# A decoder layer on one core: the samples' window values issued by SyncE ahead of three-part bias tables, and the prompt's scores after a unit's values

**Profiler page.** The page is one execution under the profiler, slowest core; times in us unless marked ns, Lnnn a source line. Parts: engine busy times, 40 slices in busy tenths (PEclk is TensorE's granted clock), DMA queues, the critical chain, the costliest instruction groups (busy, mean ns, idle before and its releaser), DMA issues. The chain is left out here.

```text
span 3284.9 us, 41198 instructions
## 1 busy us (share of the span) xinstructions
PE 2616.2 (80%) x16047; PEld 2072.5 (63%) x16047; DVE 1348.7 (41%) x2196; ACT 953.5 (29%) x1279; POOL 727.1 (22%) x546
## 2 busy tenths in 40 slices
PE   8896488869957778649844569999898996999970
PEld 8864345549935667649833458888645544777750
DVE  1131355545437443520177511111132204888858
ACT  1100165542231111120244121111000114777740
POOL 2230044342211111242244121111000151110004
PEclk9898589989976787779956679999897898999985
DMA  4454500021100000021000121111213006999973
GB/s 125 110 166 71 135 1 1 1 80 45 34 26 34 1 1 1 4 87 48 21 1 1 55 106 48 38 48 38 80 32 138 0 0 265 398 393 401 395 295 141
DMA packets 82477, 317.51 MB, mean 97 GB/s; under 512 B 14414, under 2 KB 32478, under 8 KB 61654
## 3 DMA queue, kind: packets, MB, share of 16 engines
q1 hardware_dynamic: 56198, 255.78, 21.9%
q10 hardware_dynamic: 17552, 34.47, 3.4%
q0 software_dynamic: 8608, 25.65, 2.2%
HBM read 281.50 MB, written 38.55 MB: 97 GB/s over the span
## 5 line engine op out<-in xcount | busy, mean ns | idle before, releaser
L2284 DVE TENSOR_TENSOR ex_low<-ex_raw,ex_high 128x2048 fp32r<-128x2048 f32 x138 | 308.3, 2284 | 140.3 <-ACT ex_high L2280 139.6
L2280 ACT ACTIVATE ex_high<-ex_raw 128x2048 fp32r<-128x2048 f32 x138 | 256.3, 1910 | 25.9 <-ACT o L2474 15.4
L171 PE MATMUL ps<-mg_high,mg_wg 128*128 128x344 f32 x576 | 191.0, 332 | 41.4 <-POOL mg_wg L1854 41.4
L1007 POOL TENSOR_SCALAR np_z<-np_z,np_sm 128x640 f32<-128x640 f32 (+12 forms) x128 | 128.3, 1018 | 324.6 <-DVE np_sm L978 324.6
L173 PE MATMUL ps<-mg_low,mg_wg 128*128 128x344 f32 x576 | 184.4, 320 | 0.0
L172 PE MATMUL ps<-mg_high,mg_wg 128*128 128x344 f32 x576 | 184.4, 320 | 0.0
L1872 PE MATMUL ps<-o,mg_wb 128*128 128x344 f32 x576 | 170.4, 452 | 0.0
L171 PE MATMUL ps<-hx_high,hgp_w 128*128 128x344 f32 x384 | 123.7, 322 | 42.0 <-DVE hx_low L163 42.0
L2295 PE MATMUL ps<-ex_high,ex_xh 128*128 128x512 f32 x368 | 150.2, 408 | 8.4 <-DVE ex_xl L2518 8.4
L2296 PE MATMUL ps<-ex_high,ex_xl 128*128 128x512 f32 x368 | 147.1, 400 | 0.0
L2297 PE MATMUL ps<-ex_low,ex_xh 128*128 128x512 f32 x368 | 146.9, 399 | 0.0
(11 more groups left out here) (516 smaller groups left out, 6264.0 us busy)
## 6 DMA issues: line engine op xcount, KB each, us to landing
ex_raw<-in_w_eg SPq DMA_DIRECT2D x46, 1024.0 KB, 7.1
ex_raw<-in_w_eu SPq DMA_DIRECT2D x46, 1024.0 KB, 9.5
ex_raw<-in_w_ed SPq DMA_DIRECT2D x46, 1024.0 KB, 9.6
mg_raw<-in_w_mg SPq DMA_DIRECT2D x24, 512.0 KB, 3.6
scratch_s_rows<-o ACTq DMA_DIRECT2D x23, 512.0 KB, 8.9
dnp_w<-in_w_dn SPq DMA_DIRECT2D x16, 512.0 KB, 3.6
hgp_w<-in_w_hg SPq DMA_DIRECT2D x16, 512.0 KB, 3.5
ns_pg<-in_cache ACTq DMA_DIRECT2D x32, 192.0 KB, 2.8
```

The costliest lines, as they stand in the source:

```text
L171: pe.matmul(out, w[:, 0, k, :], x.high[:, k, tokens], start=first, stop=False)
L1007: o = pool.tensor_scalar(zz, zz, sm[:, n % SLOTS, x:x + 1], None, ALU.mult)
L2280: act.activation(self.high[:, q], self.raw[:, q], ACT.Copy).then_inc(self.high_done[q], 1)
L2284: eng.tensor_tensor(self.low[:, q], self.raw[:, q], self.high[:, q], ALU.subtract).then_inc(self.low_done[q], 1)
```

**Old kernel.**

| | us |
|---|---|
| median of 3 runs | 3290.88 |
| lowest, highest | 3287.18, 3291.82 |
| the profiled execution, its own time | 3286.61 |
| its span, first to last instruction | 3284.9 |
| TensorE busy | 2616.2 (80%) |
| VectorE busy | 1348.7 (41%) |
| ScalarE busy | 953.5 (29%) |
| GpSimd busy | 727.1 (22%) |
| mean granted TensorE clock | 0.863 of full |

**Computes.**

```python
lg = einsum('bqgjd,bcgd->bgjqc', q, kc) + _head_bias(t[:, None] - cmp_end[None, :], rel_bias)
p_cmp = _masked_softmax(lg, cmp_end[None, :] <= t[:, None])
...
lg = einsum('bqgjd,bgqmd->bgjqm', q, ks) + s_bias
p_sel = _masked_softmax(lg, s_ok[:, :, None])
...
lg = einsum('bqgjd,bkgd->bgjqk', q, kw) + _head_bias(t[:, None] - w_pos[None, :], rel_bias)
p_win = _masked_softmax(lg, w_ok)
...
o = gates[..., 0:1] * o_cmp + gates[..., 1:2] * o_sel + gates[..., 2:3] * o_win
```

**Patch.**

- The eight `vw` loads move from ScalarE to SyncE, ahead of the tables.
- `Tables` is loaded in thirds of the near table's columns, the last third first, then `far`, then the other two: 24 DMAs of 192 KB in rows of 1536 bytes and 8 of 64 KB, each third with a semaphore of its own. VectorE waits for the first third and `far` at i = 0, for the second at i = 3, for the third at i = 6.
- `s_bias` has a head's rows padded to 2080 numbers, and copy r is stored r + 1 numbers further on; the tables' reads then start on multiples of 64 bytes.
- In the prompt's attention TensorE's iteration does `turn(u)`, `values(u - 1)`, then the scores. VectorE's scaling of the selected branch is split by group and placed, with `output`, between the drains of `bias(n)`; `p_sel` counts each half.

```diff
--- before.py
+++ after.py
@@ -46,6 +46,7 @@
 LSEL = 1280
 LWIN = 768
 REP = 16
+LBIAS = LSEL + LWIN + 2 * REP
 NEG = -1e30
 H4 = 4
 LEV = 7
@@ -308,7 +309,8 @@
         act.sem_inc(z_copied, 1)
         self.x.take_high(act, self.stage)
         act.wait_ge(s["biasc"], 1)
-        act.dma_start(c.dram["s_bias"].rearrange("r h l -> h r l"), self.bv[:].unsqueeze(1).to_broadcast([NH, REP, LSEL + LWIN])).then_inc(s["written"], 16)
+        to = c.dram["s_bias"]
+        act.dma_start(bass.AP(to.tensor, to.offset + 1, [[LBIAS, NH], [NH * LBIAS + 1, REP], [1, LSEL + LWIN]]), self.bv[:].unsqueeze(1).to_broadcast([NH, REP, LSEL + LWIN])).then_inc(s["written"], 16)
         act.wait_ge(s["small"], 1)
         act.activation(self.small[:].rearrange("p (n w) -> p n w", n=NW), c.ps[0:96, 4:4 + NW, 0:W], ACT.Copy).then_inc(z_copied, 1)
 
@@ -366,7 +368,7 @@
 
     def biases(self, sp):
         dr, s = self.c.dram, self.s
-        for t, src in ((self.bs, dr["s_bias"][0, :, P - 1:P + PAST]), (self.bw, dr["s_bias"][0, :, LSEL + P - 1:LSEL + P + WIN])):
+        for t, src in ((self.bs, dr["s_bias"][0, :, P:P + PAST + 1]), (self.bw, dr["s_bias"][0, :, LSEL + P:LSEL + P + WIN + 1])):
             sp.dma_start(t[:], src.unsqueeze(0).to_broadcast([NB, *src.shape])).then_inc(s["bias"], 16)
         sp.dma_start(self.own[:], dr["own"]).then_inc(s["bias"], 16)
 
@@ -661,6 +663,8 @@
 
         @block.sync
         def _(sp):
+            for b in range(NB):
+                sp.dma_start(vw[:, b], dr["state_win"][b].rearrange("(n p) f -> p n f", p=P)[:, :, P:2 * P]).then_inc(s["v"], 16)
             tables.load(sp)
 
         @block.vector
@@ -719,8 +723,6 @@
 
         @block.scalar
         def _(act):
-            for b in range(NB):
-                act.dma_start(vw[:, b], dr["state_win"][b].rearrange("(n p) f -> p n f", p=P)[:, :, P:2 * P]).then_inc(s["v"], 16)
             act.wait_ge(s["zc"], 1)
             act.activation(ec[:], Ss[:, CMP[0]:CMP[1]], ACT.Exp, bias=col(NEG_MAX + C), accum_out=col(SUM + C)).then_inc(s["ec"], 1)
             act.wait_ge(s["zw"], 1)
@@ -774,26 +776,39 @@
 
 
 
+
     LM = PAST + P
-    PIECES = 2 * (P // REP)
+    THIRD = LM // 3
+    BLOCKS = THIRD // P
 
     def __init__(self, c, sb):
         self.c, self.sb = c, sb
-        self.here = c.sem("np_tables")
+        self.here = [c.sem(f"np_tables{k}") for k in range(3)]
+        self.far_here = c.sem("np_tables_far")
 
     def allocate(self):
         self.near, self.far = self.sb("near", [P, NH, self.LM]), self.sb("far", [P, NH, P])
 
     def load(self, eng):
-        v, pitch = self.c.dram["s_bias"][0], LSEL + LWIN
-        for a in range(P // REP):
-            part = slice(a * REP, (a + 1) * REP)
-            for t, w, at in ((self.near, self.LM, 0), (self.far, P, LSEL)):
-                first = v.offset + at + P - 1 - a * REP
-                eng.dma_start(t[part], bass.AP(v.tensor, first, [[NH * pitch - 1, REP], [pitch, NH], [1, w]])).then_inc(self.here, 16)
-
-    def wait(self, dve):
-        dve.wait_ge(self.here, 16 * self.PIECES)
+        v = self.c.dram["s_bias"]
+
+        def rows_of_queries(dst, at, w, sem):
+            for a in range(P // REP):
+                first = v.offset + at + P - a * REP
+                eng.dma_start(dst[a * REP:(a + 1) * REP], bass.AP(v.tensor, first, [[NH * LBIAS, REP], [LBIAS, NH], [1, w]])).then_inc(sem, 16)
+
+        for k in range(3):
+            at = self.LM - (k + 1) * self.THIRD
+            rows_of_queries(self.near[:, :, at:at + self.THIRD], at, self.THIRD, self.here[k])
+            if k == 0:
+                rows_of_queries(self.far[:], LSEL, P, self.far_here)
+
+    def wait(self, dve, i):
+
+        if i % self.BLOCKS == 0:
+            dve.wait_ge(self.here[i // self.BLOCKS], 16 * (P // REP))
+        if i == 0:
+            dve.wait_ge(self.far_here, 16 * (P // REP))
 
 
 def spread(parts, among):
@@ -891,7 +906,7 @@
             def turn(n, m):
                 k, grp = turned[n] + m, groups(steps[n][0])[m]
                 if m == 0:
-                    pe.wait_ge(s["p_sel"], n + 1)
+                    pe.wait_ge(s["p_sel"], G * (n + 1))
                     pe.wait_ge(s["p"], n + 1)
                 if k >= 2:
                     pe.wait_ge(s["ptc"], k - 1)
@@ -922,24 +937,24 @@
                     pe.wait_ge(s["vtc"], 1)
                 before = spread(pieces, units) if pieces else [[]] * units
                 for u in range(max(units, 1)):
-                    for m in before[u]:
-                        scores(n, m)
                     if u < units - 1:
                         turn(f, u)
                     if 0 < u < units:
                         values(f, u - 1)
+                    for m in before[u]:
+                        scores(n, m)
 
         @block.vector
         def _(dve):
             link = Link(dve, s["link"])
             dve.wait_ge(s["vt"], 1)
             dve.tensor_copy(vt[:].rearrange("p k (a b) t -> p (k a) (b t)", a=2), ps[:, 2:6, :]).then_inc(s["vtc"], 1)
-            tables.wait(dve)
-
-            def bias(n):
+            def bias(n, between):
                 i, j = steps[n]
                 at = parts(i)
                 m0 = PAST - i * P
+                if j == 0:
+                    tables.wait(dve, i)
                 mx = sm[:, n % SLOTS, 0:12]
                 if n >= SLOTS:
                     dve.wait_ge(s["pt"], turned[n - SLOTS + 1])
@@ -961,6 +976,8 @@
                             o = dve.tensor_tensor_reduce(z[:, n % SLOTS, g, to:to + w], ps[:, (2 * k + g) % RING, col:col + w], t,
                                                          1.0, NEG, ALU.add, ALU.max, mx[:, x:x + 1])
                         o.then_inc(s["drained"], 1)
+                    if m < len(between):
+                        between[m]()
                 dve.wait_ge(s["drained"], G * scored[n + 1])
                 if i >= 4:
                     link(dve.tensor_tensor(mx[:, 2:6], mx[:, 2:6], mx[:, 8:12], ALU.max))
@@ -976,12 +993,12 @@
                 gates = c.gtok[:, i, :].rearrange("p (g j r) -> p j r g", g=G, j=GR)[:, j]
                 by = su.rearrange("p (r g) -> p r g", g=G)
                 dve.tensor_tensor(by, by, gates, ALU.mult).then_inc(s["su"], 1)
+
+            def scale(n, g):
+                a, e = parts(steps[n][0])[SEL]
+                zz, x = z[:, n % SLOTS, g, a:e], 18 + 2 * SEL + g
                 dve.wait_ge(s["su"], n + 1)
-                a, e = parts(i)[SEL]
-                for g in range(G):
-                    zz = z[:, n % SLOTS, g, a:e]
-                    o = dve.tensor_scalar(zz, zz, su[:, 2 * SEL + g:2 * SEL + g + 1], None, ALU.mult)
-                o.then_inc(s["p_sel"], 1)
+                dve.tensor_scalar(zz, zz, sm[:, n % SLOTS, x:x + 1], None, ALU.mult).then_inc(s["p_sel"], 1)
 
             def output(n):
                 i, j = steps[n]
@@ -991,10 +1008,15 @@
             for n in range(N + LAG + 1):
                 if 2 <= n < N + 2:
                     factors(n - 2)
+                later = [lambda g=g: scale(n - 2, g) for g in range(G)] if 2 <= n < N + 2 else []
                 if n > LAG:
-                    output(n - LAG - 1)
+                    later.append(lambda: output(n - LAG - 1))
+                done = 0
                 if n < N:
-                    bias(n)
+                    bias(n, later)
+                    done = len(chunks(steps[n][0]))
+                for act_on in later[done:]:
+                    act_on()
 
         @block.gpsimd
         def _(pool):
@@ -2771,7 +2793,7 @@
 
 OUTS = {"o_y": (T, D), "o_kvT": (P, 6, T), "o_win": (NB, WIN - 1, 2 * P), "o_conv": (P, 12, 3 + 3 * NB),
         "o_dn_p": (P, H4 * P), "o_dn_s": (P, H4 * NB, P), "o_hg_p": (P, H4, P), "o_hg_s": (P, H4 * NB, P)}
-SCRATCH = {"s_gate": ((24, NB), F32), "s_bias": ((REP, NH, LSEL + LWIN), F32), "s_x1": ((T, D), F32),
+SCRATCH = {"s_gate": ((24, NB), F32), "s_bias": ((REP, NH, LBIAS), F32), "s_x1": ((T, D), F32),
            "s_row": (((EB + 2) * P, 1), U32), "s_rows": ((EB * P, D), F32)}
```

**Outcome.** Faster: a run takes 2.8% less time than it did.

| | before | after |
|---|---|---|
| median, us | 3289.03 (4 runs) | 3195.22 (4 runs) |
| lowest, highest | 3285.05, 3291.82 | 3191.93, 3197.22 |
| profiled execution, own time | 3286.61 | 3196.87 |
| its span | 3284.9 | 3195.1 |

The median before counts one run more than the 3290.88 above. The ratio of after to before is 0.9715, 95% interval 0.9698 to 0.9732: 94 us less. I had forecast 3217, 3200 to 3240.

A forecast was written before the change was run, and what follows sets the result against it. Bounds: ScalarE held by its value issues and TensorE by slow value transfers, then TensorE's waits on VectorE's drains. Gains of 43 and 31 us, 74 off 3286.6, gave 3212.6, adjusted to 3217 us; range 3200 to 3240.

The forecast's parts named there:

- Part 1: Finish stage: values first on SyncE free ScalarE; stage ends at 331 instead of 374.4, gain 43 us, ends 33 and 46.
- SyncE's last issue: Finish stage: it ends only when SyncE has issued all 40 DMAs, at 329 to 334.5 with tables at 115 GB/s.
- the 1.5 us to the first byte: Finish stage, values: an allowance from issue to first byte, 1 to 3 us, with no row behind it.
- the price I set on the extra packets: Near table in thirds: three times the packets; 128 more per engine cost at most 3.6 us.
- Rival A: Finish stage: tables cost by number of DMAs, 2.4 us each, not bytes; gain 10 instead of 43, 3250 us; chance 0.07.
- Part 2: Prompt's attention: scores behind values and scaling between drains remove TensorE's waits; gain 31 us, ends 15 and 42.
- The 1.6 us for more waiting on ScalarE: Prompt's attention: deduction from the 32.6 us sum for more waiting on ScalarE's copies, leaving 31 us.
- its busy time unchanged: Prompt's attention: TensorE's drain waits fall from 50.6 to 15 us or less while its busy time stays the same.
- C: Prompt's attention: TensorE's clock rises earlier, so i = 1 runs at the high level; some 10 us, 3207 us; chance 0.10.
- D: Prompt's attention: TensorE's clock stays low, through i = 5 costing 95 us, 3312 us; chance 0.03.
- B: Prompt's attention: TensorE's waits only move to later scores; gain there about 10 us, 3238 us; chance 0.13.
- E: Finish stage: it does not wait for the values, so the change does nothing there; 3260 us; chance 0.01.

The follow-up runs named there:

- values_on_scalar: The changed kernel, but ScalarE issues the window values as before, beside SyncE's table thirds in the new layout; 3232.77 us in one run.

**Why the prediction was wrong.**

**Part 1: right, 3.5 us too small against this profile.** The softmax chain moved by 37.9 us (forecast 37.3), the products started at 311.18 (310.5), the values' own rate was 289 GB/s from 303 to 308 us (290). What followed took 16.7 us (17.2). The term that was off is SyncE's last issue: 329 to 334.5 forecast, 326.67 measured, because the thirds moved at 165 GB/s where I took 115. The issues ended 27.0 to 29.3 us after the stage's start in all six profiles with this stage, against 29.6 to 35.1 forecast, and the products ended 0.5 to 2.1 us behind the last issue, not ahead of it. No row gave the 1.5 us to the first byte or the 2.4 from the last byte to the products; in after the values had moved by about 308.4 and the products began at 311.18, where I had 308.1 and 310.5. I had put the tables' rate as nearest to the 104 GB/s of 4608-byte rows beside the values; whole tables with the values gone run at 118, thirds at 132 to 179 in the same window. Of the price I set on the extra packets (up to 3.6 us) no run shows anything. With the products binding the gain was 46.5 in this profile, beside my upper end of 46; at 43 to 45.5 in the other five the forecast of 43 is nearly met.

**The number of DMAs.** The Trainium skill, "DMA: Bandwidth & Descriptors", section "Anatomy of one DMA — SWDGE (gpsimd) path", fits about 2 us fixed to each DMA issued from GpSimd; charged to the 16 extra DMAs without any overlap, that would be an estimated 32 us. These DMAs came from SyncE and were queued, and no such cost shows: 32 DMAs with short rows ended their stage 11 us before 16 with long ones. Rival A, with 2.4 us for each DMA by the rows, falls too.

**Part 2: the waits right, the clock left out, the sum 19 us too small**: 50 us instead of 31, beyond my end of 42. Of the 19, 7 are idle time, 10.5 TensorE's busy time (11 less in i = 2 to 7, 0.6 more in i = 1), 1.5 the ends of the stage. The idle time fell by 38 us where I had 32.6: for i = 2 and 3, 0.15 us a step were left and not 0.6, with VectorE scaling behind a drain and hardly ever late for the next; i = 4 and 5 kept 0.4 a step (forecast 0.5). The 1.6 us for more waiting on ScalarE, for which I had no row, did not come either; those waits fell from 5.1 to 1.4. The step that failed is "its busy time unchanged". It left out the clock: the dips were in the earlier trace rows, 0.94 to 0.97 over 253 us, and one of them in the earlier trace rows as products that took 1.55 us instead of 0.88. I used that pair to price rivals C and D and never asked what the waits had to do with it. The dips are worth 11 us.

**Rivals.** B did not happen: VectorE's waits for scores stay (91 us in after), TensorE's do not. C did not: i = 1 is still at 0.52, the clock rose 48.6 us into the block instead of 52.7. D did not. E is refuted by values_on_scalar: with the values late the stage is 32 us longer. On the second part a page bears that I had used only for C: the Trainium skill, "TensorE: Matmul & The Clock Gate", Part 1, says that idleness throttles the clock and activity releases it. The runs agree in direction, with waits of at most 2.4 us.

**The range** was too narrow since part 1 met its upper end in this profile and part 2 passed its own: 3203 was the sum of ends that lacked the clock's 11 us. The upper end was added wrongly as well: rival B with the short end of part 1 is 3290.9 less 33 less 10, 3248 us and not 3240. That did not decide anything here.

**What to carry to other kernels.**

Where two queues share the DMA engines, look at the packets of each: once both were full, they took turns one for one here, so the queue with small packets got the small share. Put what is waited for first in one queue, or let the other queue wait for it. And when waits between TensorE and a drain are to be removed, read the granted clock of the stage: a value a few per cent below 1.00 can be time that comes back with the waits, here over a quarter on top of them (11 us on 38).

**What the runs showed that was not expected.**

- Where TensorE waited 1.6 to 2.4 us once a step, the granted clock fell to 1.2 GHz for a short stretch behind six to nine of these waits, in 334 to 343 us. With the waits down to 1.4 us and less it did not fall again once it was up, and it did when the waits were put back under the new order of TensorE's work.
- Tables written to 16 partitions at a time went at 118 to 129 GB/s in rows of 4608 bytes and at 124 to 185, varying from one execution to the next, in rows of 1536; the values, over all 128, at 289 in rows of 512. The start of the rows (64-byte boundary or not) and their pitch made no measurable difference. What limits the tables was not tried.
- How far a queue runs ahead is worth knowing to a stage that ends with the last issue: the eight loads of values were issued in 5.3 us with nothing ahead of them, against 14.8 us beside the tables in thirds and 38.13 beside the whole tables.
